# Warm-up matmuls in the router and a new order of ACT and DVE in the dense expert stage

## The chip, the cores and the metric

One core of one Trainium2 chip runs the whole program. The metric is the device time of one execution in microseconds (us); the fewer the better. The engines are TensorE (PE in the profile; its weight loads are PEld), VectorE (DVE), ScalarE (ACT), GpSimd (POOL) and SyncE (SP), which here issues the loads of the weights.

## The reference

Two blocks of two layers each over 256 tokens of width 1024, all in float32. The first block's layers end in a grouped mixture of experts, and that is all the change touches (`moe0` of layer 0 and `moe1` of layer 1):

```python
scores = jax.nn.sigmoid((t @ router_w).astype(jnp.float32))
sel = scores + router_b.astype(jnp.float32)
group_score = lax.top_k(sel.reshape(-1, N_GROUPS, per_group), TOP_K)[0].sum(-1)
best_group = jnp.argmax(group_score, axis=-1)
in_group = (jnp.arange(N_EXPERTS) // per_group)[None, :] == best_group[:, None]
_, top_idx = lax.top_k(jnp.where(in_group, sel, -jnp.inf), TOP_K)
...
for e in range(N_EXPERTS):
    he = jax.nn.silu(t @ w_gate[e]) * (t @ w_up[e])
    y = y + combine[:, e:e + 1] * (he @ w_down[e]).astype(jnp.float32)
```

There are 16 experts in 4 groups, each with a hidden width of 512; a token uses two experts of one group.

## The kernel before

**Products.** Float32 matmuls are made of three faster ones: a weight piece of 128x2048 numbers is split into a high part (`w_hi`, ACT, line 2159) and a low part (`w_lo`, DVE, line 2808), and PE adds high*high, high*low and low*high. A piece that is so split is 1 MB, and `split(n)` in the code means piece n of the stage. There are three `w_hi`/`w_lo` buffers, so the split of piece n waits until PE is done with piece n - 3.

**The stream of weights.** SP loads pieces in one fixed order into six slots. A load waits until its slot's last holder is finished with, and all later loads wait behind it.

**The router** (`router(layer)`, PE line 1307, DVE line 3028). PE makes the scores, 64 matmuls of 16 columns. DVE then ranks experts and groups in a long row of small operations. PE enters three times, with a few small matmuls each: sums over tokens (`group_sums`, lines 1320 to 1322), a transpose (line 1325) and a broadcast (line 1330). The order of the four groups by their number of tokens decides which expert weights are loaded; DVE gives it (`order`), SP reads it and starts the loads, and when the first piece is there and its high part is made, PE begins the dense stage (line 1356).

**The dense stage** (`moe`). The group with the most tokens is computed for all 256 tokens, in eight steps c = 0 to 7. Step c multiplies `gate` c and `up` c (48 matmuls each, lines 1368 to 1370; the first piece in lines 1356 to 1361) and `down` c - 1 (24 matmuls, lines 1388 to 1390). In every step, `product(c)` on DVE and a SiLU on ACT make the hidden values. Pieces have running numbers: `down` 4 is piece 16, `gate` 7 is piece 20. n = at["gate", c, 0] is the number of `gate` c.

**The pair work.** The smallest group is computed for 64 slots, two experts at a time, in two rounds q = 0 and q = 1, and is spread between the dense products. Its weights come through the same six slots, but are used unsplit. One round is: `pair_up` of four `pgate` pieces into bank 6 and of four `pup` pieces into bank 7 (line 1413), `pair_silu(q)` on ACT (line 2321), `pair_product(q)` on DVE (line 3188), `pair_turn(q)` on PE (four transposes into bank 6, line 1421), `pair_turned(q)` on ACT (line 2326), which copies bank 6 away. The semaphore `pair_hid` counts these steps in order. Then eight `pair_down` (line 1431) follow, `pair_out` on ACT (line 2331) and `pair_scatter` on PE (line 1440). PE's order by hand, of what matters here:

- c = 4: ..., `down` 3, `pair_turn(0)`, then c = 5: `gate` 5, `pgate` 0 and 1 of q = 1, `up` 5, ...
- c = 6: `gate` 6, the last two `pup` of q = 1, `up` 6, `pair_turn(1)`, `down` 5, three `pair_down`
- c = 7: `gate` 7, three `pair_down`, `up` 7, two `pair_down`, `down` 6, `pair_scatter`, `down` 7

The waits of PE that tie it to ACT and DVE here are for `pair_hid` of 4 (`pair_turned(0)` is done) ahead of the first `pgate` of q = 1, and for `pair_product(q)` ahead of `pair_turn(q)`:

```python
def pair_up(kind, q, j):
    if kind == "pgate" and j == 0:
        ...
            pe.wait_ge(sem("pair_hid"), 9 * layer + 4)
...
def pair_turn(q):
    pe.wait_ge(sem("pair_hid"), 9 * layer + 4 * q + 2) 
```

In layer 0, DVE also sums the modulation of the next layer in between (`ada_parts`, line 2918), three parts a step.

`warm(n, b)` (line 1108) is n matmuls of 128x256 into bank b whose result nobody reads. It is used in other places of the kernel. In float32, as here, each is two instructions in the profile.

Of the kernel before, what the change touches and what calls it, by code (L numbers as in the profile page):

```python
# [314 lines left out]
def build(nc, a, out):  # L315
    ctx = ExitStack()
    with ctx:
# [5 lines left out]
        def sem(name):  # L323
            if name not in sems:
                sems[name] = ctx.enter_context(nc.semaphore(name))
            return sems[name]
# [27 lines left out]
        def bank(b, n=1):  # L354
            return psum[:, b, :] if n == 1 else psum[:, b:b + n, :].rearrange("p b n -> p (b n)")
# [302 lines left out]
        TPS, n = {}, 0  # L658
# [281 lines left out]
        def _(pe):  # L940
# [366 lines left out]
            def router(layer):  # L1307
                for k in range(KD):
                    pe.wait_ge(sem("norm_dve" if k % 2 else "norm_act"), 4 * (2 * layer + 1) + k // 2 + 1)
                    for t in range(NT):  # L1310
                        m = pe.matmul(bank(4)[:, NE * t:NE * t + NE], hT[:, k, P * t:P * t + P], router_w[:, k, :],
                                      start=k == 0 and t == 0, stop=k == KD - 1, skip_group_check=True)
                m.then_inc(sem("router_ps"), 1)
                if layer == 0:
                    pe.wait_ge(sem("mod_moved"), 2)
                    gate_row(1, 0)

                pe.wait_ge(sem("group_picked"), layer + 1)
                picked = rt[:, 392:400]
                pe.matmul(bank(6)[:, 0:8], K["ones"], picked, start=True, stop=True).then_inc(sem("group_sums"), 1)  # L1320
                pe.matmul(bank(7)[:, 0:8], K["ones"], picked, start=True, stop=False)
                pe.matmul(bank(7)[:, 0:8], K["neg_from"], picked, start=False, stop=True).then_inc(sem("group_sums"), 1)
                pe.wait_ge(sem("comb_tok"), layer + 1)
                for t in range(NT):
                    m = pe.transpose(bank(5)[0:NE, P * t:P * t + P], comb_tok[:, NE * t:NE * t + NE], ident)
                m.then_inc(sem("comb_T_ps"), 1)
                pe.wait_ge(sem("comb_T"), layer + 1)
                pe.wait_ge(sem("places_in"), layer + 1)
                for e in range(4):
                    m = pe.matmul(bank(6 + e // 2)[:, T * (e % 2):T * (e % 2) + T],  # L1330
                                  bc(ident[0:NE, e:e + 1], [NE, P]), comb_t, start=True, stop=True)
                    if e % 2:
                        m.then_inc(sem("comb_ps"), 1)

            def moe(nm):

# [647 lines left out]
        def _(act):  # L1984
# [314 lines left out]
            def moe(nm, norm_nm):  # L2299

                m_ = PL.swi[nm]
                G0, U0, at, layer = m_["base"], m_["split"], m_["at"], int(nm[-1])

                def split(n):
                    if n < MOE_SPLIT:
                        split_piece(nm, n, n)

                def gathered(k):

                    act.wait_ge(sem("gathered"), 8 * layer + k + 1)  # L2310
                    gain, shift = NGAIN[norm_nm][:, k:k + 1], NSHIFT[norm_nm][:, k:k + 1]
                    act.activation(slots_a[:, k, :], bank(6)[:, 0:T], ACT.Identity, bias=shift, scale=gain)
                    act.activation(slots_b[:, k, :], bank(6)[:, T:T + P], ACT.Identity, bias=shift, scale=gain)\
                       .then_inc(sem("side_act"), 1)

                def pair_silu(q):

                    act.wait_ge(sem("pair_used"), 24 * layer + 8 * q + 4)
                    if q == 1:
                        act.wait_ge(sem("pair_hid"), 9 * layer + 4)  # L2320
                    act.activation(pair_hid, bank(6), ACT.Silu).then_inc(sem("pair_hid"), 1)

                def pair_turned(q):

                    act.wait_ge(sem("pair_hid"), 9 * layer + 4 * q + 3)
                    act.activation(pair_hid_t[q], bank(6), ACT.Copy).then_inc(sem("pair_hid"), 1)

                def pair_out():

                    act.wait_ge(sem("pair_used"), 24 * layer + 24)  # L2330
                    act.activation(pair_y, bank(6, 2), ACT.Copy).then_inc(sem("pair_hid"), 1)

                for n in range(3):
                    split(n)
                for c in range(WIDE):
                    n = at["gate", c, 0]
                    if c == 4:
                        pair_silu(0)
                    act.wait_ge(sem("w_used"), U0 + n + 1)
                    act.wait_ge(sem("hid_ready"), max(G0 + c, 1))  # L2340
                    act.activation(flat(hid[c % 2]), bank(4), ACT.Silu).then_inc(sem("silu_done"), 1)
                    if c == 0:
                        split(3)
                        act.wait_ge(sem("sel_T_ps"), 2 * layer + 1)
                        act.activation(flat(sel_t[:, 0:2, :]), bank(6), ACT.Copy).then_inc(sem("side_act"), 1)
                        split(4)
                    else:
                        if c < PAIR_FROM:
                            gathered(4 * c - 4)
                        if layer == 1 and c == ROW_AT:  # L2350
                            row_moved(4, 6)
                        split(n + 3)
                        if c == 5:
                            pair_silu(1)
                        if c == 6:
                            pair_turned(1)
                        if c == 7:
                            pair_out()
                        split(n + 4)
                        if c < PAIR_FROM:  # L2360
                            gathered(4 * c - 2)
                        if c == 4:
                            pair_turned(0)
                        split(n + 5)

                def slots(r):

                    if r == 0:
                        act.wait_ge(sem("w_used"), U0 + at["up", WIDE - 1, 0] + 1)
                        act.wait_ge(sem("side_act"), 6 * layer + 6)  # L2370
                        act.wait_ge(sem("side_dve"), 6 * layer + 6)
                    act.activation(h_hi[:, :, P * r:P * r + P], slots_a[:, :, P * r:P * r + P], ACT.Copy)\
                       .then_inc(sem("slots_split_hi"), 1)

                def turned(e):

                    act.wait_ge(sem("hid_turned"), SPARSE * layer + e + 1)
                    act.activation(flat(hid_hi[:, e % 2]), bank(2), ACT.Copy).then_inc(sem("hid_round"), 1)

                slots(0)  # L2380
                slots(1)
                for e in range(SPARSE):
                    n = at["egate", e, 0]
                    split(n + 2)
                    split(n + 3)
                    if e > 0:
                        turned(e - 1)
                    act.wait_ge(sem("w_used"), U0 + n + 2)
                    act.wait_ge(sem("hid_ready"), G0 + WIDE + min(e, 1))
                    if e > 1:  # L2390
                        act.wait_ge(sem("hid_turned"), SPARSE * layer + e - 1)
                    act.activation(flat(hid[e % 2]), bank(4), ACT.Silu).then_inc(sem("silu_done"), 1)
                    for j in range(n + 4, at["egate", e + 1, 0] + 2 if e + 1 < SPARSE else MOE_SPLIT):
                        split(j)
                turned(SPARSE - 1)
# [192 lines left out]
        def _(dve):  # L2588
# [532 lines left out]
            def moe(nm, norm_nm, then):  # L3121
# [69 lines left out]
                for c in range(1, WIDE):  # L3191
                    n = at["gate", c, 0]
                    if c < PAIR_FROM:
                        gathered(4 * c - 3)
                    if c == 6:
                        pair_product(1)
                    split(n + 3)
                    ada_parts(c, 0)
                    product(c)
                    if c == 4:  # L3200
                        pair_product(0)
                    if c < PAIR_FROM:
                        gathered(4 * c - 1)
                    split(n + 4)
                    ada_parts(c, 1)
                    if c < WIDE - 1:
                        split(n + 5)
                    ada_parts(c, 2)
# [359 lines left out]
```

## Time and profile before

| | |
|---|---|
| median of 3 runs | 2273.58 us (2270.06 to 2277.37) |
| the profiled execution | 2273.58 us, span of its instructions 2271.8 us |
| mean granted clock of TensorE | 0.984 of full speed |
| PE busy | 2175.1 us, 96% of the span |
| DVE busy | 1406.5 us, 62% |
| ACT busy | 1031.4 us, 45% |
| router and dense stage of layer 0 | about 227 to 447 us of the span |
| router and dense stage of layer 1 | about 743 to 964 us |

The span runs from the first to the last instruction of the profiled execution, and all places below are us from its start. The execution that was profiled took exactly the median.

### The profile page before, as it was taken

The numbers are of one execution on the slowest core, as the hardware profiler recorded it, in microseconds if no ns is written. First come the engines' busy times: TensorE is split into PE (matmuls) and PEld (weight loads), VectorE is DVE, ScalarE is ACT, GpSimd is POOL, SyncE is SP. The second block draws the span as 40 slices with busy tenths as digits, with TensorE's granted clock in tenths as the row PEclk, the third lists the DMA queues.
The fourth block names the chain that finished last, engine by engine and source line by source line (L and its number), as shares of the span: only waits on it lengthen the run. The fifth ranks groups of instructions, "written<-read, shape, count | busy, mean of one in ns | idle before, by whom it ended". The sixth has DMA issues, their size and how long they took to land.

```text
span 2271.8 us, 33241 instructions
## 1 busy us (share of the span) xinstructions
PE 2175.1 (96%) x14202; PEld 1794.1 (79%) x14202; DVE 1406.5 (62%) x1456; ACT 1031.4 (45%) x1155; POOL 74.4 (3%) x138
## 2 busy tenths in 40 slices
PE   6998899999999899999999999989999999999999
PEld 4777777678787777678788897888888888888887
DVE  5767745589775743489756556356556575635664
ACT  4343422367545423277644445335445444535443
POOL 2030000000000000000000000000000000020000
PEclk9999899999999899999999999999999999999999
DMA  9863869999670859999555550006555556433553
GB/s 349 299 213 132 280 243 374 367 345 361 214 261 1 273 185 319 330 341 361 195 193 186 177 181 4 4 4 222 185 186 162 199 169 204 148 98 119 196 185 113
DMA packets 267315, 475.62 MB, mean 209 GB/s; under 512 B 9425, under 2 KB 151825, under 8 KB 262945
## 3 DMA queue, kind: packets, MB, share of 16 engines
q1 hardware_dynamic: 256128, 431.81, 55.2%
q0 software_dynamic: 11040, 41.70, 5.4%
q8 instruction: 112, 1.84, 0.3%
q14 instruction: 35, 0.28, 0.0%
HBM read 471.33 MB, written 2.14 MB: 208 GB/s over the span
## 4 chain that ended last, share of the span: by engine, by line
PE 86%; DVE 6%; ACT 4%; DMA 2%; issue 1%; POOL 0%; ACTq 0%; DVEq 0%; SPq 0%; POOLq 0%
PE psum L1076 14%; PE psum L1078 7%; PE psum L1093 3%; PE psum L1095 3%; PE psum L1094 3%; PE psum L1044 3%; PE psum L1046 3%; PE psum L1045 3%; PE psum L1413 3%; PE psum L1368 2%; PE psum L1369 2%; PE psum L1370 2%; PE psum L1525 2%; PE psum L1527 2%; PE psum L1526 2%; DVE w_lo L2808 2%
## 5 line engine op out<-in xcount | busy, mean ns | idle before, releaser
L2808 DVE TENSOR_TENSOR w_lo<-ring,w_hi 128x2048 fp32r<-128x2048 f32 x267 | 609.8, 2288 | 288.3 <-ACT w_hi L2159 282.3
L2159 ACT ACTIVATE w_hi<-ring 128x2048 fp32r<-128x2048 f32 x267 | 510.7, 1915 | 365.9 <-PE psum L1095 119.9
L1076 PE MATMUL psum<-h_both,w_hi 128*128 128x512 f32 x1408 | 499.7, 399 | 1.7 <-DVE h_both L3500 1.3
L1078 PE MATMUL psum<-h_both,w_lo 128*128 128x256 f32 x1408 | 395.3, 281 | 0.0
L1076 PEld LDWEIGHTS psum<-h_both,w_hi 128*128 128x128 f32 x1408 | 264.5, 188 | 68.3 <-issue 1.7
L1078 PEld LDWEIGHTS psum<-h_both,w_lo 128*128 128x128 f32 x1408 | 265.9, 189 | 1.4
L2808 DVE TENSOR_TENSOR w_lo<-pool,w_hi 128x2048 fp32r<-128x2048 f32 x70 | 160.4, 2291 | 107.4 <-ACT w_hi L2159 107.0
L2159 ACT ACTIVATE w_hi<-pool 128x2048 fp32r<-128x2048 f32 x70 | 134.1, 1916 | 164.3 <-DMA pool<-in_exp_w_up 60.7
L2181 ACT ACTIVATE pool<-psum 128x512 f32<-128x512 f32 x88 | 52.6, 598 | 261.5 <-PE psum L1078 261.5
L1044 PE MATMUL psum<-w_hi,h_both 128*128 128x512 f32 (+1 forms) x352 | 141.7, 403 | 6.8 <-DVE h_both L2818 3.2
L1368 PE MATMUL psum<-h_both,w_hi 128*128 128x256 f32 x480 | 139.1, 290 | 0.1
L1093 PE MATMUL psum<-w_hi,hid_hi 128*128 128x512 f32 x352 | 138.2, 393 | 0.0
L1095 PE MATMUL psum<-w_hi,hid_lo 128*128 128x512 f32 x352 | 137.6, 391 | 0.0
L1094 PE MATMUL psum<-w_lo,hid_hi 128*128 128x512 f32 x352 | 137.2, 390 | 0.0
L1046 PE MATMUL psum<-w_lo,h_both 128*128 128x512 f32 (+1 forms) x352 | 136.9, 389 | 0.0
L1045 PE MATMUL psum<-w_hi,h_both 128*128 128x512 f32 (+1 forms) x352 | 136.8, 389 | 0.0
L1369 PE MATMUL psum<-h_both,w_hi 128*128 128x256 f32 x480 | 135.8, 283 | 0.0
L1370 PE MATMUL psum<-h_both,w_lo 128*128 128x256 f32 x480 | 135.7, 283 | 0.0
L1525 PE MATMUL psum<-w_hi,h_both 128*128 128x512 f32 x256 | 102.7, 401 | 1.6 <-DVE w_lo L2808 1.6
L1368 PEld LDWEIGHTS psum<-h_both,w_hi 128*128 128x128 f32 x480 | 91.9, 191 | 12.5 <-issue 10.0
L1527 PE MATMUL psum<-w_lo,h_both 128*128 128x512 f32 x256 | 100.6, 393 | 0.0
L1526 PE MATMUL psum<-w_hi,h_both 128*128 128x512 f32 x256 | 100.4, 392 | 0.0
(476 smaller groups left out, 3839.9 us busy)
## 6 DMA issues: line engine op xcount, KB each, us to landing
ring<-in_ffn_pre_w_in SPq DMA_DIRECT2D x44, 1024.0 KB, 5.1
ring<-in_ffn_post_w_in SPq DMA_DIRECT2D x44, 1024.0 KB, 5.1
pool<-in_exp_w_up SPq DMA_DIRECT2D x40, 1024.0 KB, 8.1
ring<-in_exp_w_gate SPq DMA_DIRECT2D x36, 1024.0 KB, 7.6
ring<-in_exp_w_down SPq DMA_DIRECT2D x30, 1024.0 KB, 7.2
ring<-in_ada_w SPq DMA_DIRECT2D x24, 1024.0 KB, 7.2
ring<-in_ffn_pre_w_out SPq DMA_DIRECT2D x22, 1024.0 KB, 5.0
ring<-in_ffn_post_w_out SPq DMA_DIRECT2D x22, 1024.0 KB, 5.0
```

The source lines that it names most:

```text
L1044: pe.matmul(dst, h_hi[:, d, ts], wh[:, k, :], start=d == 0, stop=False)
L1045: pe.matmul(dst, h_lo[:, d, ts], wh[:, k, :], start=False, stop=False)
L1046: m = pe.matmul(dst, h_hi[:, d, ts], wl[:, k, :], start=False, stop=last)
L1076: pe.matmul(o.rearrange("p (s n) -> p s n", s=2), wh[:, k, fs], h_both[:, :, k, :], start=k == 0, stop=False, skip_group_check=True)
L1078: m = pe.matmul(o[:, 0:T], wl[:, k, fs], h_hi[:, k, :], start=False, stop=k == KD - 1, skip_group_check=True)
L1093: pe.matmul(o, hh[:, f, ts], wh[:, f, hs], start=c == 0 and f == 0, stop=False)
L1094: pe.matmul(o, hh[:, f, ts], wl[:, f, hs], start=False, stop=False)
L1095: m = pe.matmul(o, hl[:, f, ts], wh[:, f, hs], start=False, stop=end and f == 1)
L1368: pe.matmul(o, wh[:, k, fs], h_hi[:, k, :], start=k == 0, stop=False)
L1369: pe.matmul(o, wh[:, k, fs], h_lo[:, k, :], start=False, stop=False)
L2159: act.activation(w_hi[:, (s["split"] + r) % 3, :], piece(s["pieces"][r]), ACT.Copy)\
L2808: dve.tensor_tensor(w_lo[:, slot, :], piece(s["pieces"][r]), w_hi[:, slot, :].bitcast(F32), ALU.subtract).then_inc(sem("w_lo"), 1)
```

## The change

Three `warm` calls are put into the router on PE, all into bank 2. On ACT, `pair_silu(1)` at c = 5 and `pair_out` at c = 7 go behind `split(n + 4)`, and `pair_turned(0)` at c = 4 goes behind `split(n + 5)`, which is piece 16. On DVE, `pair_product(1)` at c = 6 goes behind `split(n + 3)`, which is piece 20, and behind one `ada_parts`. No other instruction is added or removed; PE's own order in the dense stage stays as it is.

```diff
@@ router, PE
+                warm(9 if layer else 4, 2)
                 pe.wait_ge(sem("group_picked"), layer + 1)
...
                 pe.matmul(bank(7)[:, 0:8], K["neg_from"], picked, start=False, stop=True).then_inc(sem("group_sums"), 1)
+                warm(5, 2)
                 pe.wait_ge(sem("comb_tok"), layer + 1)
...
                         m.then_inc(sem("comb_ps"), 1)
+                warm(3 if layer else 7, 2)
@@ moe, ACT
                         split(n + 3)
-                        if c == 5:
-                            pair_silu(1)
                         if c == 6:
                             pair_turned(1)
-                        if c == 7:
-                            pair_out()
                         split(n + 4)
                         if c < PAIR_FROM:
                             gathered(4 * c - 2)
+                        if c == 5:
+                            pair_silu(1)
+                        if c == 7:
+                            pair_out()
+                        split(n + 5)
                         if c == 4:
                             pair_turned(0)
-                        split(n + 5)
@@ moe, DVE
                         gathered(4 * c - 3)
+                    split(n + 3)
+                    ada_parts(c, 0)
                     if c == 6:
                         pair_product(1)
-                    split(n + 3)
-                    ada_parts(c, 0)
                     product(c)
```

## Rows read from the trace of the kernel before

**Rows 1.** The page's first part: busy time and share of each engine.
```profile
PE 2175.1 (96%) x14202; PEld 1794.1 (79%) x14202; DVE 1406.5 (62%) x1456; ACT 1031.4 (45%) x1155; POOL 74.4 (3%) x138
```

**Rows 2.** Timeline of PE, both routers (start, us; in brackets the idle time before).
```profile
234.58 0.39 PE L1320 MATMUL psum<-pool,keep 128*128 128x8 f32 x2 [2.32 <-DVE pool L3058]
238.47 0.60 PE L1325 MATMUL psum<-keep,pool 128*16 128x128 f32 x2 [2.78 <-DVE pool L3090]
239.64 3.77 PE L1330 MATMUL psum<-pool,keep 16*128 16x256 f32 x8 [0.57 <-DVE pool L3104]
245.86 0.55 PE L1356 MATMUL psum<-h_both,w_hi 128*128 128x256 f32 x1 [2.45 <-issue]
...
743.55 3.71 PE L1311 MATMUL psum<-router_w,pool 128*128 128x16 f32 x32
751.33 0.60 PE L1320 MATMUL psum<-pool,keep 128*128 128x8 f32 x2 [4.07 <-DVE pool L3058]
762.58 0.55 PE L1356 MATMUL psum<-h_both,w_hi 128*128 128x256 f32 x1 [2.38 <-issue]
```

**Rows 3.** Stretches, PE: length, busy (instructions), granted clock, DMA share, GB/s.
```profile
246.00:252.00 6.00, 6.00 (x29) 0.50 1.11 353
762.60:767.40 4.80, 4.80 (x22) 0.50 1.10 348
...
746.00:747.00 1.00, 1.00 (x11) 0.99 0.74 92
747.00:748.00 1.00, 0.26 (x2) 0.50 0.76 246
```

**Rows 4.** Timeline of PE, end of c = 6, layers 0 and 1.
```profile
399.61 0.60 PE L1421 MATMUL psum<-keep,pool 128*128 128x128 f32 x4
406.65 5.37 PE L1431 MATMUL psum<-pool 128*64 128x512 f32 x24 [0.97 <-ACT pool L2326]
...
917.71 0.60 PE L1421 MATMUL psum<-keep,pool 128*128 128x128 f32 x4
```

**Rows 5.** Timeline of ACT, end of c = 4, layers 0 and 1.
```profile
359.45 0.58 ACT L2326 ACTIVATE pool<-psum 128x512 f32<-128x512 f32 x1
365.45 1.91 ACT L2159 ACTIVATE w_hi<-ring 128x2048 fp32r<-128x2048 f32 x1 [5.42 <-DMA ring<-in_exp_w_down]
...
880.70 1.91 ACT L2159 ACTIVATE w_hi<-ring 128x2048 fp32r<-128x2048 f32 x1 [5.82 <-DMA ring<-in_exp_w_down]
```

**Rows 6.** Timeline of DVE, c = 6, layers 0 and 1.
```profile
395.90 0.74 DVE L3188 SCALAR_TENSOR_TENSOR pool<-pool,psum 128x512 f32<-128x512 f32 x1
406.15 2.29 DVE L2808 TENSOR_TENSOR w_lo<-ring,w_hi 128x2048 fp32r<-128x2048 f32 x1 [9.51 <-ACT w_hi L2159]
408.36 1.28 DVE L2918 SCALAR_TENSOR_TENSOR pool<-pool,cact 128x1024 f32<-128x1024 f32 x1
...
922.23 2.29 DVE L2808 TENSOR_TENSOR w_lo<-ring,w_hi 128x2048 fp32r<-128x2048 f32 x1 [9.52 <-ACT w_hi L2159]
```

**Rows 7.** A stretch, all engines: PE, PEld, DVE, ACT, POOL, clock, DMA share, GB/s.
```profile
365.00:405.00 40.00, 40.00 (x246) 29.63 (x243) 17.02 (x13) 9.90 (x8) 2.12 (x4) 1.00 1.05 380
```

**Rows 8.** Timeline of PE and DVE, first dense products of layer 0.
```profile
252.49 2.08 PE L1361 MATMUL psum<-h_both,w_lo 128*128 128x256 f32 x16
254.41 0.28 PE L1368 MATMUL psum<-h_both,w_hi 128*128 128x256 f32 x1
...
249.84 2.29 DVE L2808 TENSOR_TENSOR w_lo<-pool,w_hi 128x2048 fp32r<-128x2048 f32 x1 [1.69 <-ACT w_hi L2159]
```

**Rows 9.** Timeline of PE, first pair products of q = 1, layers 0 and 1.
```profile
361.82 1.94 PE L1413 MATMUL psum<-ring,pool 128*64 128x512 f32 x8
...
879.92 1.94 PE L1413 MATMUL psum<-ring,pool 128*64 128x512 f32 x8
```

**Rows 10.** Timeline of SP: the load that waits for those products, layer 0.
```profile
363.80 0.89 SPq L740 DMA_DIRECT2D ring<-in_exp_w_up  x2
```

**Rows 11.** The chain that ended last, 340 to 440 us: the load of piece 20.
```profile
393.99 10.19 DMA ring<-in_exp_w_gate
```

## Prediction

> **What bounds the kernel.** I read the page first. PE is busy for 96% of the span [rows 1], so with few exceptions a microsecond in which PE stands still, or runs at half clock, is a microsecond of the time. Next I read the list of waits and the timeline of PE over the two places that the change touches. In the router the reader is to see PE idle between small matmuls, 2.3, 2.8 and 2.5 us in layer 0 and longer in layer 1, because DVE has the ranking [rows 2]. The stretches show what else this costs: the first dense products, with PE fully busy again, still run at a granted clock of 0.50 (1.2 GHz) for 6 us in layer 0 and 4.8 us in layer 1 [rows 3]. In the dense stage PE has no idle time to speak of; its largest wait there is 0.97 us, for `pair_turned(1)` [rows 4]. Last I read ACT and DVE there. They are not short of time; they sit idle for weights that haven't landed: ACT 5.4 us before it splits piece 16 [rows 5], DVE 9.5 us before piece 20 [rows 6]. From 365 to 405 us the DMA engines' share is 1.05 at 380 GB/s [rows 7]: the stream is full. This is what decides the change: each move on ACT or DVE puts a short operation that was ready behind a weight split that waits for a landing.
>
> **The warm-ups.** Layer 0: two instructions for each of 4, 5 and 7 warm-ups. The broadcast, of the same 256 columns, took 3.77 us for 8 instructions at half clock [rows 2], 0.47 us each, so about 0.23 at full clock: 1.9, 2.3 and 3.3 us. The first two fit into the gaps of 2.32 and 2.78 us; the third begins earlier than before, as a faster broadcast saves 1.8 us, and has 1.8 + 2.45 us. So they delay nothing in layer 0 if the clock stays up. What they give: the first dense products ran 0.21 us apart (29 in 6 us), later ones 0.12 apart (16 in 1.92 us) [rows 3, 8]. The 48 matmuls of `gate` 0 from 245.86 would end at 251.6, but `up` 0 needs its low part, ready at 249.84 + 2.29 = 252.1; it began at 254.41 [rows 8]. Gain 2.2 us.
> Layer 1: the same calculation gives 22 x 0.09 = 2.1 us at best [rows 3]. But here the clock fell before the place of the first warm-up: 0.99 in the stretch of 746 us, with PE busy all of it on the 16-column score matmuls, and 0.50 from 747 [rows 2, 3]. The 9 warm-ups would then start at half clock: 18 x 0.47 = 8.5 us in a gap of 4.07 [rows 2], up to 4.4 us late, with DVE's ranking, the order for SP and all loads behind it; if it comes back for the second half of them, 4.2 + 2.1 = 6.3 us, 2.2 us late. From then on the gaps are as short as in layer 0, and the first dense products may find the full clock. Bounds for layer 1: -2.1 to +4.4. I take 0: 2.2 us late and 2.1 us gained, since the row at 747 us is the nearest to the first warm-ups and layer 0's are to the others.
> The Trainium skill ("TensorE: Matmul & The Clock Gate", What's actually happening) puts it that the throttled state is the default and activity releases it. By that, taken alone, both layers would keep full clock and the warm-ups would give 4.3 us. The trace agrees for the restart after idle time, but not for the score matmuls, over which the clock fell with PE busy.
>
> **ACT, c = 4.** `pair_turned(0)` ran at 359.45 for 0.58 us, in ACT's wait for piece 16. Now it comes behind the split of piece 16, which starts only when that has landed, at 365.45: 365.45 + 1.91 + 0.58 = 367.9 [rows 5]. Its reader is the first `pgate` product of q = 1, which overwrites the same bank; PE is there at 361.82 [rows 9]. Stall 6.1 us. Layer 1: 880.70 + 1.91 + 0.58 = 883.2 against 879.92 [rows 5, 9]: 3.3 us. Piece 16 can't land earlier for that, its load was issued before. Nor does the stream run ahead meanwhile: SP's next load, at 363.80, is for a slot that this very pair product frees [rows 10], so it is late by the same amount, with everything behind it. Behind the moved copy on ACT stands the SiLU of `gate` 5, late by 0.6 us, with a whole `up` product as cover.
> **ACT, c = 5 and 7.** `pair_silu(1)` behind piece 18 costs nothing: its reader is `pair_product(1)`, which now comes after 408 us anyway. `pair_out` goes behind one more split: 1.9 + about 1.2 us (two banks, twice the 0.58). Its reader, `pair_scatter`, comes after the 24 matmuls of `down` 6; the same 24 of `down` 5 took 5.7 us, from 399.96 (transposes over) to the 0.97 us of idle time before 406.65 [rows 4]. Nothing, as long as that piece lands within 2 us; if not, up to 2 us.
>
> **DVE, c = 6.** `pair_product(1)` ran at 395.90, and `pair_turn(1)` on PE at 399.61 [rows 4, 6]. Now it comes behind the split of piece 20 and an `ada_parts`: 408.36 + 1.28 + 0.74 = 410.4 [rows 6]. Stall 410.4 - 399.6 = 10.8 us; `down` 5, ready long before, stands behind the transposes on PE. What comes back: PE's wait of 0.97 us before `pair_down`, since the copy for it no longer stands between splits. Left 9.8 us. Layer 1, without an `ada_parts`: 922.23 + 2.29 + 0.74 = 925.3 against 917.71, 7.5 us [rows 4, 6]. Piece 20's landing is tied to PE as well: its load took 10.19 us from the release of its slot by the last `pup` product [rows 11], so it moves along with the stall at c = 4, and the two add up. After the stall the stream again waits for slots that `pair_down` frees, so nothing is caught up.
> Could PE do `down` 5 meanwhile? The Trainium skill ("TensorE: Matmul & The Clock Gate", Step-by-step: what each phase is for) says that only weight loads are pulled ahead and matmuls stay in program order. If they did not, 5.7 us of each stall at c = 6 would be filled. No row here shows a matmul overtaking another.
>
> **The clock after the stalls.** In the router, with idle gaps of 2.3 to 4.1 us, the clock fell, and the first full stretch after it lost 22 to 29 times 0.09 us, 2.0 to 2.7 [rows 2, 3]. The stalls of 6.1, 10.8 and 7.5 us are longer than any of these gaps: 2.2 us each. That of 3.3 us: half, 1.1. Sum 7.7; bounds 0 (hidden behind loads that land late anyway) and 4 x 2.7 = 10.8.
>
> **Sum.** Stalls 6.1 + 3.3 + 9.8 + 7.5 = 26.7; clock 7.7; warm-ups -2.2. In all +32 us. The profiled execution took 2273.6 us (span 2271.8 and 1.8 around it), which is the median of the runs: 2305 us, 1.4% slower. A measurement of this kernel can tell about 0.3%, 6.8 us, from no change.
>
> **Rivals.**
> 1. *No stall, the warm-ups count: not slower.* If pieces 16 and 20 landed before PE needs the pair results, the moves would be free. It takes landings 6.1 and 10.8 us earlier in layer 0. For it: the moves let weights be split as soon as they land. Against: ACT and DVE sat idle for exactly these landings in both layers [rows 5, 6], and the stream was full [rows 7]. Result: -4.3 and -1.0 us, 2268 us, within 0.3%. It decides from the point where piece 20's low part and the product end before 399.6 us. Chance 0.08; to be faster by more than 6.8 us, more must come from the clock than rows show: 0.02.
> 2. *Only the move on DVE costs.* If piece 16 lands before 359.3 us, say because SP gets ahead, 9.4 us of stalls and 3.3 of clock vanish: +19 us, 2293 us. Layer 1's stall of only 3.3 us speaks for it, layer 0 against. Chance 0.10.
> 3. *Worse: late warm-ups, and stalls that grow.* Every stall at 2.7 us of clock, the warm-ups of layer 1 late by 4.4 us, with `pair_out` late too: 26.7 + 10.8 + 4.4 - 2.2 + 2 = +42, 2315 us. Chance 0.08.
>
> **The numbers.** Forecast, all four stalls with some clock loss: 0.72, from 22.4 us (26.7 - 4.3, no clock loss) to 40: 2296 to 2313. With rivals 2 and 3 the range is 2288 to 2316; outside remain rival 1 and its tails. Slower 0.90, same 0.08, faster 0.02.
>
> **What the profile after would show.** PE idle for about 6 and 3 us before the first `pgate` product of q = 1, put down to ACT's copy; about 10.8 and 7.5 us idle before the transposes of line 1421, put down to DVE's product; no wait before line 1431; clock 0.50 after each of the longer stalls. Layer 0's first dense products 0.12 us apart from the start, and `up` 0 6.3 instead of 8.5 us after `gate` 0 began. The forecast is wrong if pieces 16 and 20 land earlier relative to PE, or if the stream makes up the time afterwards.

## The result, and the profile after

| | before | after |
|---|---|---|
| median | 2273.10 us (4 runs, 2270.06 to 2277.37) | 2307.17 us (4 runs, 2306.14 to 2313.21) |
| ratio after / before | | 1.0154, 95% interval 1.0130 to 1.0178 |
| profiled execution, span | 2271.8 us | 2304.1 us |

The changed kernel is 1.5% slower: 34.1 us by the medians, 32.3 us by the spans of the two profiled executions. The forecast was 2305 us. In the changed kernel's line numbers the three warm-ups add 1, 2 and 3, so line 1421 of before is 1424 here, 1413 is 1416, and 3188 is 3191.

The page of the changed kernel first. PE did the same work and 66 small matmuls more, and its share went from 96% to 95% though its busy time rose by 20 us [rows 1]:

```profile
PE 2194.8 (95%) x14268; PEld 1807.5 (78%) x14268; DVE 1406.4 (61%) x1456; ACT 1031.1 (45%) x1155; POOL 74.5 (3%) x138
```

Part of the added busy time is the same matmuls at half clock; the rest of the loss is idle. The list of waits of the changed kernel, PE (us in total, times, longest), names the idle part; of before neither line is in that list:

```profile
PE psum L1424 <- DVE pool L3191: 17.8, 2, 10.8
PE psum L1416 <- ACT pool L2329: 8.2, 2, 6.5
```

The timeline of PE of the changed kernel shows the four places, which were at 361.82, 399.61, 879.92 and 917.71 us without a wait [rows 4, 9]:

```profile
367.14 3.68 PE L1416 MATMUL psum<-ring,pool 128*64 128x512 f32 x8 [6.53 <-ACT pool L2329]
418.75 1.11 PE L1424 MATMUL psum<-keep,pool 128*128 128x128 f32 x4 [10.81 <-DVE pool L3191]
904.35 1.94 PE L1416 MATMUL psum<-ring,pool 128*64 128x512 f32 x8 [1.66 <-ACT pool L2329]
949.24 1.11 PE L1424 MATMUL psum<-keep,pool 128*128 128x128 f32 x4 [6.95 <-DVE pool L3191]
```

Read the durations too. The eight products at 367.14 took 3.68 us where the same eight took 1.94 [rows 9], while those at 904.35 took 1.94 as before, and the four transposes after the two longer waits took 1.11 instead of 0.60 us [rows 4]: three of the four waits cost clock. The releasers, in the timeline of ACT and DVE of the changed kernel:

```profile
364.70 1.91 ACT L2162 ACTIVATE w_hi<-ring 128x2048 fp32r<-128x2048 f32 x1 [7.81 <-DMA ring<-in_exp_w_down]
366.51 0.58 ACT L2329 ACTIVATE pool<-psum 128x512 f32<-128x512 f32 x1
...
412.61 1.91 ACT L2162 ACTIVATE w_hi<-ring 128x2048 fp32r<-128x2048 f32 x1 [11.77 <-DMA ring<-in_exp_w_gate]
...
414.55 2.29 DVE L2811 TENSOR_TENSOR w_lo<-ring,w_hi 128x2048 fp32r<-128x2048 f32 x1 [10.55 <-ACT w_hi L2162]
416.76 1.28 DVE L2921 SCALAR_TENSOR_TENSOR pool<-pool,cact 128x1024 f32<-128x1024 f32 x1
417.95 0.74 DVE L3191 SCALAR_TENSOR_TENSOR pool<-pool,psum 128x512 f32<-128x512 f32 x1
```

The 0.58 us copy of line 2329 was ready long before, but stands behind a split that idled 7.81 us for a landing; the 0.74 us product of line 3191 stands behind landing, split and `ada_parts`. And the stream did not use the time. The stretches of the changed kernel around the first stall (length, PE busy, granted clock, DMA share, GB/s):

```profile
362.00:364.00 2.00, 0.00 (x0) 0.67 0.86 301
364.00:366.00 2.00, 0.00 (x0) 0.50 0.12 49
366.00:368.00 2.00, 0.85 (x2) 0.50 0.00 0
368.00:370.00 2.00, 2.00 (x8) 0.50 0.00 0
370.00:372.00 2.00, 2.00 (x6) 0.50 0.33 39
372.00:374.00 2.00, 2.00 (x9) 0.77 0.80 275
```

In the column before the last the DMA share falls to nothing for 4 us: the next load waits for the slot that the stalled product frees. It was issued at 363.80 us [rows 10] and now at 370.87:

```profile
370.87 0.89 SPq L740 DMA_DIRECT2D ring<-in_exp_w_up  x2
```

The load of piece 20 started at 393.99 and took 10.19 us [rows 11]; in the chain that ended last of the changed kernel it is

```profile
402.16 10.42 DMA ring<-in_exp_w_gate
```

8.17 us later, which is exactly how much later PE's last `pup` product of that stage began. The whole difference by milestones of PE (us after minus before at the start of each, layer 0 and layer 1):

| start of | layer 0 | layer 1 |
|---|---|---|
| router's score matmuls | +1.2 | +22.1 |
| `gate` 0 | +1.3 | +23.3 |
| `up` 0 | -1.3 | +22.7 |
| first turn, c = 4 | -1.3 | +22.7 |
| first `pgate` of q = 1 (stall) | +5.3 | +24.4 |
| `up` 5 (its clock) | +8.2 | +24.4 |
| second turn, c = 6 (stall) | +19.1 | +31.5 |
| first `pdown` (its clock) | +20.7 | +33.4 |
| sparse stage | +20.6 | +33.4 |

Before the first router the two kernels are the same, so the +1.2 us there is not the change's.

### The profile page after: what moved, and what is told of

Its sections match the earlier page's. It is cut to its first block, busy times and chain, and to the rows that moved or that the text cites. A ratio compares the mean times of both kernels' runs of the same rounds, so it can differ in the third digit from the quotient of the medians.

```text
span 2304.1 us, 33373 instructions
## 1 busy us (share of the span) xinstructions
PE 2194.8 (95%) x14268; PEld 1807.5 (78%) x14268; DVE 1406.4 (61%) x1456; ACT 1031.1 (45%) x1155; POOL 74.5 (3%) x138
## 4 chain that ended last, share of the span: by engine, by line
PE 86%; DVE 6%; ACT 4%; DMA 2%; issue 1%; POOL 0%; SPq 0%; ACTq 0%; DVEq 0%; POOLq 0%
PE psum L1076 14%; PE psum L1078 7%; PE psum L1093 3%; PE psum L1095 3%; PE psum L1094 3%; PE psum L1044 3%; PE psum L1046 3%; PE psum L1045 3%; PE psum L1416 3%; PE psum L1371 2%; PE psum L1372 2%; PE psum L1373 2%; PE psum L1528 2%; PE psum L1530 2%; PE psum L1529 2%; PE psum L1111 2%
```

## The experiments

Eight kernels were run, in two groups of four, each group beside runs of the kernel before on the same chip (medians of before 2272.07 us and 2272.31 us).

**The moves and the warm-ups one by one.** `e1_dve_move` is the kernel before with this alone:

```diff
                         gathered(4 * c - 3)
-                    if c == 6:
-                        pair_product(1)
                     split(n + 3)
                     ada_parts(c, 0)
+                    if c == 6:
+                        pair_product(1)
```

> The kernel before with one edit: in the lists of c=6 VectorE's pair_product(1) stands behind split(20) and ada_parts; no warm-up is added and ScalarE's order is as before. Theory A (the stall lasts until the last quarter of the streamed weights has landed, and the earlier stall at c=4 neither shortens nor lengthens it): PE waits about 10.8 us in layer 0 and 7.5 us in layer 1 ahead of the second turn, and loses some 2 us after each to the lower clock; span +20 to +22, about 2294 us. Theory B (the stall at c=4 takes work off this one, so alone it is longer and takes in what c=4 cost): +30 us, about 2304. Theory C (the landing does not hold the split, no stall): within 2 us of the kernel before.

Measured: 2293.32 us, ratio 1.0090 (1.0072 to 1.0109), +20.4 us by the ratio and +21.3 by the medians; span +19.9. Waits of PE in this kernel:

```profile
PE psum L1421 <- DVE pool L3188: 17.3, 2, 10.2
```

Up to the second turn layer 0 lost 10.4 us and layer 1 another 7.2, with 1.5 and 2.5 us more up to `pdown`. That is theory A; the stall needs nothing from the one at c = 4.

`e2_act_c4` is the kernel before with this alone:

```diff
                         if c < PAIR_FROM:
                             gathered(4 * c - 2)
-                        if c == 4:
-                            pair_turned(0)
                         split(n + 5)
+                        if c == 4:
+                            pair_turned(0)
```

> The kernel before with one edit: in the lists of c=4 ScalarE's pair_turned(0) stands behind its split. Theory A (a stall of PE adds to the time in full, as PE sets the end): a wait of some 6.5 us in layer 0 and 1.7 us in layer 1, the measured ones of the changed kernel, and about 2.8 us of lower clock behind the longer one; +11 us, about 2284. Theory B (what waits at c=4 is given back at the landing of c=6, so that this part alone is free): 0 to +3 us, 2273 to 2276.

Measured: 2283.50 us, ratio 1.0052 (1.0034 to 1.0071), +11.8 us by the ratio and +11.4 by the medians; span +7.2, low because the stretch ahead of the first router happened to be 1.8 us shorter in this execution and the part behind the last milestone shorter too. Theory A: from the first turn to the second, layer 0 lost 7.6 us (6.2 of stall, 1.4 of clock), and 7.0 of them were still lost at `pdown`, so only 0.6 us, most of the wait that stood there before, came back. Its timeline of PE:

```profile
365.91 2.83 PE L1413 MATMUL psum<-ring,pool 128*64 128x512 f32 x6 [6.08 <-ACT pool L2326]
...
887.07 3.10 PE L1413 MATMUL psum<-ring,pool 128*64 128x512 f32 x8 [2.48 <-ACT pool L2326]
```

In layer 1 the wait was 2.48 us here against 1.66 in the changed kernel, and here the eight products took 3.10 us instead of 1.94: this one did cost clock, 1.7 us up to `up` 5.

`e3_warm_only` is the kernel before with the three `warm` calls of the change alone:

```diff
+                warm(9 if layer else 4, 2)
...
+                warm(5, 2)
...
+                warm(3 if layer else 7, 2)
```

> The kernel before with one edit: the three warm-ups as the change has them (4, 5, 7 matmuls in layer 0 and 9, 5, 3 in layer 1 on bank 2), with ScalarE's and VectorE's orders as before. Theory A (what the milestones of the changed kernel show: layer 0 gains 2.4 us up to the first up-product, layer 1 loses 0.6 us): about -2 us, 2271. Theory B (both layers are warmed alike): -4 to -5 us, 2268.5. Theory C (the added matmuls only cost their own time): +2 us, 2275.

Measured: 2274.57 us, ratio 1.0012 (1.0000 to 1.0024), +2.5 us by the medians, with 0 to 5.4 us inside the interval. This is not theory A, nor B; the size is nearest to C, but not for C's reason. The router, layer 0, in the timelines of PE in the changed kernel and in this one:

```profile
240.66 1.99 PE L1332 MATMUL psum<-pool,keep 16*128 16x256 f32 x8 [0.65 <-DVE pool L3107]
242.58 4.98 PE L1111 MATMUL psum<-keep 128*128 128x256 f32 x14
247.21 0.47 PE L1359 MATMUL psum<-h_both,w_hi 128*128 128x256 f32 x1
```

```profile
237.85 2.90 PE L1332 MATMUL psum<-pool,keep 16*128 16x256 f32 x8 [0.64 <-DVE pool L3107]
240.68 5.70 PE L1111 MATMUL psum<-keep 128*128 128x256 f32 x14
246.03 0.47 PE L1359 MATMUL psum<-h_both,w_hi 128*128 128x256 f32 x1
```

The 14 instructions of the third warm-up took 4.98 and 5.70 us, not 3.3, because most of them ran at half clock with PE fully busy. In the changed kernel the clock fell under them (0.80 from 242 to 244 us, 0.50 from 244 to 246); in this one it had begun to fall under the broadcast ahead of them (0.69 from 238 to 240 us) and was 0.50 from 240 to 244. In `e6` and `e7` the 14 took 6.1 us. In four of the five kernels with warm-ups they end after the weights are ready. In the five profiled kernels without warm-ups (before, `e1`, `e2`, `e4`, `e9`) `gate` 0 began 2.01 us after ACT's first weight split every time; in the five with them (the changed kernel, `e3`, `e6` to `e8`) 2.39, 3.90, 3.70, 3.78 and 2.01 us. What the full clock then brings is partly eaten: from that split to `up` 0 it took 9.1 to 10.6 us without (mean 10.0), 7.9 to 9.8 with (mean 9.1). The gain is 0.9 us, not 2.2.

That count begins at the split and covers layer 0 alone. From the router's first score matmul to `up` 0, a stretch that takes in the ranking too, layer 0 took 26.3 to 28.1 us without warm-ups (mean 27.4) and 25.2 to 27.5 with them (mean 26.6). The five with them fall into two kinds: 25.2 in the changed kernel and `e8`, the whole 2.2 us of the forecast, and 27.5 in `e3`, `e6` and `e7`, nothing. Layer 1 took 26.9 to 28.5 us without (mean 27.3), and 27.0 to 29.0 in the four kernels with the change's numbers (mean 27.9). So layer 0 gained 0.8 us on average, layer 1 lost 0.6, and together the warm-ups gain about 0.2 us in these ten profiles, less than the spreads. The mean granted clock would mislead here: it was 0.987 to 0.990 in all twelve executions of `e3`, against 0.981 to 0.986 in the 18 of the kernel before, and the time was no shorter.

A further loss in this profile stands at c = 6. PE came to the second turn 2.45 us earlier than before (2.3 us of it this execution had by chance ahead of the router already), and piece 20 landed only 1.2 us earlier. PE at the first `pair_down`:

```profile
405.41 3.12 PE L1434 MATMUL psum<-pool 128*64 128x512 f32 x8 [2.17 <-ACT pool L2329]
```

and the stretches of the same kernel there:

```profile
404.00:406.00 2.00, 0.59 (x4) 1.00 0.91 335
406.00:408.00 2.00, 2.00 (x8) 0.51 0.15 58
408.00:410.00 2.00, 2.00 (x8) 0.64 0.12 12
```

The wait of 0.97 us [rows 4] grew to 2.17, and behind it the clock fell to 0.51, which cost 1.6 us more. Of the lead of 2.45 us nothing was left at the sparse stage (+0.3). This is one execution; that it happens in the others is not shown.

`e4_moves_only` is the changed kernel without its three `warm` calls:

```diff
-                warm(9 if layer else 4, 2)
...
-                warm(5, 2)
...
-                warm(3 if layer else 7, 2)
```

> The changed kernel without its three warm-ups: all four moves on ScalarE and VectorE, the router's matmuls as in the kernel before. Theory A (the parts add up): about 2 us above the changed kernel, some 2309 us, +35 against the kernel before. Theory B (the router's warm-ups bring more work ahead of the stream and lengthen the stalls at c=4 and c=6 by what they save, since the stalls end with a landing): equal to the changed kernel within 0.5 us.

Measured: 2306.61 us, ratio 1.0146 (1.0124 to 1.0168), +33.2 us by the ratio and +34.5 by the medians. The changed kernel has 1.0154: no difference, which is B's number, but B's reason is not shown, as the stalls at c = 4 and c = 6 of layer 0 were 6.2 and 9.8 us here and 6.5 and 10.8 there, and such amounts also vary between executions. The ratios of the parts multiply to the whole: 1.0090 x 1.0052 x 1.0012 = 1.0155, with 1.0154 measured; and 1.0090 x 1.0052 = 1.0142 against 1.0146 for all moves, so that the moves at c = 5 and c = 7, which only this kernel and the changed one have, cost nothing that can be measured; they were not run alone.

**Stall and clock apart.** `e6_filled` keeps PE busy on throwaway matmuls while it would wait:

```diff
@@ the changed kernel, PE, ahead of a pgate product
+                        if q == 1:
+                            warm(3 if layer else 13, 7)
@@ pair_turn
+                    if q == 1:
+                        pe.wait_ge(sem("pair_hid"), 9 * layer + 5)
+                        warm(14 if layer else 22, 6)
```

> The changed kernel with TensorE kept at work in its four stalls: 13 (layer 0) and 3 (layer 1) throwaway matmuls on bank 7 ahead of the first gate product of the second pair, 22 and 14 on bank 6 ahead of the second turn, each begun when TensorE would begin to wait. Theory A (behind each stall of more than some 2 us the granted clock is 0.50, and that costs 2.8 us behind the first and some 4.4 us behind the two at c=6, on top of the stalls): the stalls last as before, the clock stays at 1.00, and the kernel is some 7 us under the changed one, about 2300 us, ratio to the kernel before 1.012. Theory B (what is lost behind the stalls is lost to the weights that have not landed, not to the clock): no difference from the changed kernel, 2307 us.

Measured: 2302.42 us, ratio 1.0133 (1.0113 to 1.0153), 4.8 us under the changed kernel by the ratios, with intervals that overlap; the span is 6.2 us under. What the times leave unclear the timeline of PE in this kernel settles:

```profile
360.93 5.78 PE L1111 MATMUL psum<-keep 128*128 128x256 f32 x26
367.70 1.94 PE L1418 MATMUL psum<-ring,pool 128*64 128x512 f32 x8 [1.00 <-ACT pool L2334]
...
405.49 9.66 PE L1111 MATMUL psum<-keep 128*128 128x256 f32 x44
416.10 0.66 PE L1429 MATMUL psum<-keep,pool 128*128 128x128 f32 x4 [0.95 <-DVE pool L3196]
```

and its stretches:

```profile
366.00:368.00 2.00, 1.00 (x6) 1.00 0.00 0
368.00:370.00 2.00, 2.00 (x12) 1.00 0.00 0
...
410.00:415.00 5.00, 5.00 (x24) 1.00 0.78 286
415.00:420.00 5.00, 4.05 (x20) 1.00 0.36 105
```

The useful work starts no earlier (367.70 and 416.10 against 367.14 and 418.75, the second by the 2.3 us that the first no longer lost and a little more), but the clock stays at 1.00 and the eight products take 1.94 us again. From the stall to the next milestone the changed kernel lost 2.85, 1.54 and 1.92 us at its three long stalls (the middle one after getting back the 0.97 us wait); this one lost 0.00, -0.98 and 0.06. The clock's part is 2.85 + 2.52 + 1.86 = 7.2 us. Theory A.

**What the wait at c = 6 consists of.** `e7_small_pdown` is the changed kernel with smaller loads ahead of piece 20 in the queue (two lines of the loader):

```diff
-     src = src[P * half:P * half + P, :].rearrange("p (h n) -> p h n", h=2)
+     src = src[P * half:P * half + P, :].rearrange("p (h n) -> p h n", h=2)[:, :, 0:128]
...
-     sp.dma_start(dst[:, :, e, :], src).then_inc(sem(f"landed{pc['slot']}"), 16)
+     sp.dma_start(dst[:, :, e, 0:128] if kind == "pdown" else dst[:, :, e, :], src).then_inc(sem(f"landed{pc['slot']}"), 16)
```

> The changed kernel, but of the pair's down-product weights only the first 128 of 512 columns in each half are loaded; the rest of those products works on what lies in the buffer. Theory A (the wait at c=6 lasts until the transfers queued ahead of the next gate weights are through): with three quarters of those transfers left out the weights of VectorE's split land earlier, and the wait of layer 0 ahead of the second turn shrinks from 10.8 us to some 4 to 6 us. Theory B (the wait is set by VectorE's and ScalarE's own work in their new order): it stays at 10 to 11 us.

Measured (one run, 2303.58 us; this kernel leaves out three quarters of the pair's down weights, so it is read only for its waits), PE in this kernel:

```profile
414.08 1.12 PE L1424 MATMUL psum<-keep,pool 128*128 128x128 f32 x4 [6.76 <-DVE pool L3191]
```

The split of piece 20 began 6.6 us after `up` 6 instead of 10.7, and the wait shrank by 4.1 us, from 10.81 to 6.76; in layer 1 from 6.95 to some 5.1. ACT's and DVE's orders are those of the changed kernel. The wait is the landing plus a fixed tail of split and product, as theory A has it; the amount is a little outside its 4 to 6 us.

**Is there a better version?** `e9_early_copy` takes the one wait of the dense stage away, in the direction opposite to the change:

```diff
                     else:
...
+                        if c == 6:
+                            pair_turned(1)
                         split(n + 3)
...
-                        if c == 6:
-                            pair_turned(1)
```

> The kernel before with one edit: ScalarE's pair_turned(1) ahead of its first split of c=6, no warm-ups. Theory A (only the 0.97 us wait of layer 0 goes): -1 us, about 2271. Theory B (that wait moves to the next landing): no difference.

`e8_warm_and_early` has the same move and, against `e9_early_copy`, this:

```diff
+                warm(5 if layer else 4, 2)
...
+                warm(5, 2)
...
+                warm(8 if layer else 7, 2)
```

> The kernel before with warm-ups (4, 5, 7 matmuls in layer 0; 5, 5, 8 in layer 1, fewer at the place where the change adds 9) and with ScalarE's pair_turned(1) ahead of its first split of c=6 instead of behind it. Theory A (the 2.2 us that the warm-ups brought up to the second turn were given back at a wait for the copy that stands behind a landing, and at the low clock behind that wait): with the copy ahead of the landing the gain stays; -2.5 to -4 us, about 2269. Theory B (the transfers set the pace, and what is gained ahead of a landing is waited for at the next one): within 1 us of the kernel before, about 2272.

Measured: `e9_early_copy` 2271.74 us, ratio 0.9997 (0.9987 to 1.0007); `e8_warm_and_early` 2274.42 us, ratio 1.0007 (0.9997 to 1.0016). PE at the first `pair_down`, in the one and in the other:

```profile
405.06 2.37 PE L1431 MATMUL psum<-pool 128*64 128x512 f32 x10
```

```profile
404.07 2.37 PE L1434 MATMUL psum<-pool 128*64 128x512 f32 x10
```

Neither waits there any more, and both kept the full clock: against the turn just before, `pdown` began 1.0 us earlier than in the kernel before in either. So the wait went as theory A says, but its 1 us is too small for the times to show, and the 2.5 to 4 us expected of the warm-ups with it did not come; for that kernel the time speaks for theory B, and it speaks against the wait at c = 6 as the whole reason why `e3_warm_only` did not gain. Its profiled execution (2269.59 us) was the fastest of its twelve, so its span says nothing about the gain. In that profile layer 0 gained 2.2 us up to `up` 0. In layer 1 the last 16 of its filler instructions ran slow (6.31 us), `gate` 0 began 4.31 us after the split instead of 2.01, and nothing was gained. Why the times of `e3` and `e8` lie a little above the kernel before, and not just level with it, stays open. No version that was run beats the kernel before by more than can be measured.

## Why the prediction was right or wrong, step by step

**The stalls.** Right in place, releaser and, for three of four, size. Layer 0, c = 4: 6.1 predicted, 6.6 by the milestones. Layer 0, c = 6: 10.8 predicted, 10.8 in the list of waits, and the 0.97 us came back. Layer 1, c = 6: 7.5 against 7.1. The weak one is layer 1, c = 4: 3.3 predicted, 1.7 measured (2.5 in `e2`). The working was sound but its row was an outlier. It took piece 16's split at 880.70, 7.05 us after the first turn [rows 5]; in nine other profiled kernels it began 5.4 to 6.4 us after it. A landing read off one execution carried 0.7 to 1.6 us of chance, of no matter in a stall of 10 us and half of one of 3. That the two stalls of a layer add up was right: `e1` and `e2` give 20.4 and 11.8 us apart, 34.5 together (`e4`).

**The clock after them.** 7.7 us predicted; 2.85 + 2.52 + 1.86 = 7.2 shown by `e6` against the changed kernel. The split among the places was off: the long stalls cost 2.4 us on average, not 2.2, and the short one nothing, not 1.1. (29 times 0.09 is 2.6, not 2.7; that touches the upper bounds alone.)

**The stream.** Right: the next load went out 7.07 us later, the DMA share fell to 0.00 from 366 to 370 us, and the load of piece 20 moved by 8.17 us with PE's `pup` products.

**Matmuls stay in order.** During 10.81 us of idle PE the 24 matmuls of `down` 5 were ready and none ran before the transposes of line 1424; the first began at 419.52 us. This agrees with the Trainium skill ("TensorE: Matmul & The Clock Gate", Step-by-step: what each phase is for), by which matmuls stay in program order. Weight loads, which by the same section are pulled ahead, did not get past this wait either:

```profile
418.75 0.71 PEld L1424 LDWEIGHTS psum<-keep,pool 128*128 128x128 f32 x4 [11.02 <-DVE pool L3191]
419.52 0.77 PE L1391 MATMUL psum<-w_hi,hid_hi 128*128 128x512 f32 x1
```

**The warm-ups.** This is the step that missed. The term was -2.2 us (layer 0 -2.2, layer 1 0). Measured alone they gave +2.5 us (0 to +5.4), and next to the moves 1.0154 against 1.0146, nothing. These parts of the reasoning were off. "So they delay nothing in layer 0 if the clock stays up": the clock did not stay up, and the third warm-up took 5.0 to 6.1 us, not 3.3. The first dense products did run 0.12 us apart and `up` 0 began 5.9 us after `gate` 0 (6.3 predicted), but `gate` 0 itself began up to 1.9 us late. So the gain from the scores to `up` 0 was 2.4 us in the changed kernel's own profile and 0.8 on average, and layer 1, taken as 0, lost 0.6 on average. And in the profile of `e3` a lead of PE was used up at c = 6, where the copy of line 2329 stands behind piece 20's landing; but without that wait (`e8`) the warm-ups brought nothing measurable either. So the size of the term is refuted, its cause up to `up` 0 is read from ten profiles, and what follows is only partly shown. In layer 1 the reasoning held better: the 18 instructions took 5.50 us here and 5.7 to 6.6 in `e3`, `e6` and `e7`, against 6.3 predicted and 8.5 at half clock throughout,

```profile
769.48 5.50 PE L1111 MATMUL psum<-keep 128*128 128x256 f32 x18
...
785.88 0.55 PE L1359 MATMUL psum<-h_both,w_hi 128*128 128x256 f32 x1 [2.60 <-issue]
```

`gate` 0 came 1.2 us late (2.2 predicted; 0.6 to 2.7 in the four kernels) and won back 0.6 us; the third warm-up, of only 3, did not keep the clock up to it, as the first duration of 0.55 us shows, the same as in [rows 2].

**The moves at c = 5 and 7.** Costed at nothing, and they cost nothing: between the first `pdown` and the scatter it took 31.8 us before and 31.7 after.

The sum, +32 us, came within 0.3 us of the spans' difference and 2.1 us of the medians', with the warm-ups 2 to 5 us too favourable, and the stall of layer 1 with its clock 2.7 us too high. These two errors offset each other, which is luck. Rival 1 (no stall) and rival 2 (only DVE's move costs) are refuted by `e1` and `e2`. Of rival 3 the clock's 2.7 us was near the truth behind the three long stalls (2.85, 2.52, 1.86) and not behind the short one; the warm-ups of layer 1 were late, but by less than its 4.4 us; `pair_out` was not.

## What to carry to other kernels

Before a short operation is moved behind another on an in-order engine, look at what that other one waits for: here 0.58 and 0.74 us of work, each put behind a split that idled for a landing, cost PE the rest of that landing, the lower clock behind it (2.4 us for each long stall), and the stream did not catch up, as PE frees its slots. Take a short stall (under some 3 us) from several executions, not from one. Filler matmuls that are to keep the clock up are worth a run by themselves, since they can run slow and stand in the way of the work they are for.

## What was not expected of the hardware

- The granted clock fell under matmuls that ran without a gap: in the changed kernel 14 matmuls of 256 columns from 242.58 us on took 4.98 us, with PE busy all the time and the clock at 0.50 from 244 to 246 us. From 238 to 242 us PE was idle for 1.45 us, at full clock (length, PE busy, granted clock, DMA share, GB/s):

```profile
240.00:242.00 2.00, 1.35 (x7) 1.00 0.55 156
242.00:244.00 2.00, 2.00 (x9) 0.80 1.06 359
244.00:246.00 2.00, 2.00 (x6) 0.50 1.09 367
246.00:248.00 2.00, 2.00 (x12) 0.84 1.10 349
```

The Trainium skill ("TensorE: Matmul & The Clock Gate", What's actually happening) has activity release the throttle; here it came back only at 246 to 248 us (0.84), so a filler placed close ahead of the useful work can itself run slow and be in its way.

- Similar waits did and did not cost clock. Ahead of the first `pgate` product of layer 1, a wait of 1.66 us (the changed kernel) left the clock at 1.00; 2.48 us (`e2`) was followed by 0.50 for some 3 us. Ahead of `pdown` in layer 0, 0.97 us cost nothing and 2.17 us (`e3`) 1.6 us. These are single cases; no rule is drawn from them.
- The sparse stage of layer 0, which nothing here touches, took 149.4 us in the profiled execution of before, 151.0 in that of the changed kernel and 147.8 in `e1` and `e6`. The difference lies in ten microseconds, 30 to 40 after its start, where the clock was 0.84 and 0.82, then 0.63 and 0.69, then 1.00. So the spans of two single profiles differ by 1.6 to 3.2 us by this alone, and parts this small were read from milestones close to the edit.
